# Two token groups through each block of w_in at the start of a fused two-layer backbone

### What does this kernel compute?

```python
def mixer_ab(h, w_in, v_g, s_w, s_b, w_out):
    z = h @ w_in
    u, v, g_a, x_b, g_b = jnp.split(z, [A_W, 2 * A_W, 3 * A_W, 3 * A_W + B_W], axis=-1)
    v = layer_norm(v, v_g).reshape(bsz, L // CHUNK, CHUNK, A_HEADS, A_HEAD_DIM)
    sv = jnp.einsum('bnphc,hqp->bnqhc', v, s_w) + s_b.T[:, :, None]
    y_a = u * sv.reshape(bsz, L, A_W) * jax.nn.silu(g_a)
    ...
    f = jnp.real(jnp.fft.fft2(xb, axes=(1, 3), norm='ortho')).astype(h.dtype).reshape(bsz, L, B_W)
    y_b = f * jax.nn.silu(g_b)
    return jnp.concatenate([y_a, y_b], axis=-1) @ w_out

# reference(): for each layer
shift, scale, gate = adaln(c[:, None, :], ada_w[layer], ada_b[layer])
h = rms_norm(x, norm_g[layer]) * (1.0 + scale) + shift
# layer 0
y = mixer_ab(h, ...); yc = mixer_ab(hc, ...)       # x and ctx: x + gate * y, ctx + gate_c * yc
# layer 1
q, k, v, g = split_c(h @ w_in)                     # rotary, windowed attention with a sink
y = (o * jax.nn.silu(g)) @ w_out_c[i]
x = x + gate * y
# at the end
return rms_norm(x, final_g)
```

### What was edited?

Eight output buffers serve `xb` and eight serve `gb` in the first two groups; later tiles use three as before. In `S1` the norms and transposes of the second group come ahead of the first projection, then `xb` of both groups, `gb` of both groups, and the rest group by group. The norm of the third group moves from the `xb` steps of the second to its `v` steps. Transposes of the first group and parts of `modT` run between the adaLN slices; ScalarE applies the modulation to half of the first group. The loads of `w_in` wait for the last adaLN slice and for the seventh tile of x, and blocks 1 and 4 change places.

```diff
+    xbo += [b.t("xbo%d" % i, [128, 512], BF16) for i in range(3, 7)]
+    sgo += [a.t("sgo%d" % i, [128, 512], BF16) for i in range(3, 7)]
+    usc_at = (r.at + 31) // 32 * 32
+    b = Map(nc, usc_at, 2048)
+    xbo.append(b.t("xbo7", [128, 512], BF16))
+    sgo.append(b.t("sgo7", [128, 512], BF16))
+    out_slot = lambda i: i if i < 8 else i % 3
+    out_prev = lambda i: max([j for j in range(i) if out_slot(j) == out_slot(i)], default=None)
...
+        main = [("norm", 4)]
+        for j in range(5, 8):
+            main += [("norm", j), ("nx", j - 1)]
+        main += [("nx", 7)] + [("turn", (1, h)) for h in range(4)] + [("xb", j) for j in range(8)]
+        main += [("gb", (m, j)) for m in range(2) for j in range(4)] + [("swT", 0)]
+        for m in range(2):
             for j in range(4):
-                main += [("xb", 4 * m + j)] + ([("norm", 4 * m + 4 + j)] if 0 < m < 7 else [])
+                main += [("v", 4 * m + j)] + ([("vc", 4 * m + j - 1)] if j else []) + ([("norm", 8 + j)] if m else [])
+            for h in range(4):
+                main += [("ga", (m, h)), ("u", (m, h))]
+                main += [("vc", 4 * m + 3)] if h == 0 else [("mix", (m, h - 1))]
+                main += [("nx", 8 + 2 * h), ("nx", 9 + 2 * h)] if m and h < 2 else []
+                main += [("turn", (2, j)) for j in ((), (0,), (1,), (2, 3))[h]] if m else []
+            main.append(("mix", (m, 3)))
...
+                t = 4 * m + 4 + j
+                main += [("xb", 4 * m + j)] + ([("norm", t)] + ([("nx", t - 1)] if j else []) if m < 7 else [])
+            for j in range(4):
+                main += ([("nx", 4 * m + 7)] if m < 7 and j == 0 else []) + [("v", 4 * m + j), ("gb", (m, j)), ("vc", 4 * m + j)]
             for h in range(4):
-                main += [("norm", 4 + j) for j in (2 * h, 2 * h + 1)] if m == 0 and h < 2 else []
-                main += ([("turn", (m + 1, h))] if 0 < m < 7 else []) + [("ga", (m, h)), ("u", (m, h))]
...
-        out, at = [("norm", t) for t in range(4)] + [("turn", (0, h)) for h in range(4)], 0
-        for part, lo, hi in ((gates, 25, 31), (part1, 40, 113), (part2, 122, 197), (part3, 197, 200), (part4, 232, 246)):
-            out += main[at:lo]
+        work = [i for i, s_ in enumerate(main) if s_[0] not in ("norm", "nx", "vc", "turn", "swT")]
+        out, at = [("norm", t) for t in range(4)], 0
+        for part, lo, hi in ((gates, 16, 22), (part1, 28, 83), (part2, 91, 148), (part3, 148, 150), (part4, 174, 184)):
+            out += main[at:work[lo]]
             for i in range(lo, hi):
-                out.append(main[i])
+                out += main[work[i]:work[i + 1]]
                 out += part[(i - lo) * len(part) // (hi - lo):(i - lo + 1) * len(part) // (hi - lo)]
-            at = hi
+            at = work[hi]
...
-    WIN0 = (3, 1, 4, 2, 0)
+    WIN0 = (3, 4, 1, 2, 0)
...
+            if cb == 6:
+                e.wait_ge(*C.at("identB", 0))
+                for j in range(4):
+                    e.wait_ge(*C.at("xn", j))
+                for kp in range(4):
+                    turn_pair(("turn", 0, kp), 4, xn, (2 * kp, 2 * kp + 1), 512, (4, 5, 6, 7))
+            ada(0, cb, (0, 1))
+            if cb > 0:
+                modT_of(0, mod0, (cb - 1,), 2)
+        modT_of(0, mod0, (7,), 2)
...
+            if (w, k) == ("norm", 4):
+                for kp in (2, 3):
+                    z, n = P.of(("turn", 0, kp))
+                    e.wait_ge(*C.at("mods", (0, 0)))
+                    e.wait_ge(*P.filled(("turn", 0, kp)))
+                    for i, kk in enumerate((2 * kp, 2 * kp + 1)):
+                        o = e.activation(out=hT[0][:, kk, :], in_=P.b[z][:, i * 512:(i + 1) * 512], func=AF.Identity,
+                                         scale=AB[0][:, 0, kk:kk + 1], bias=AB[0][:, 0, 8 + kk:9 + kk])
+                    o.then_inc(P.free[z], 1)
...
-                if k >= 3:
-                    e.wait_ge(*C.at("stx", k - 3))
+                if out_prev(k) is not None:
+                    e.wait_ge(*C.at("stx", out_prev(k)))
                 e.wait_ge(*P.filled((w, k)))
-                e.copy(out=xbo[k % 3][:], in_=P.f[z][:]).then_inc(P.free[z], 1)
+                e.copy(out=xbo[out_slot(k)][:], in_=P.f[z][:]).then_inc(P.free[z], 1)
                 e.wait_ge(*P.emptied((w, k)))
-                e.dma_start(out=d_xb.ap()[k * 128:(k + 1) * 128, :], in_=xbo[k % 3][:]).then_inc(*C.landed("stx", k, k % 3))
+                e.dma_start(out=d_xb.ap()[k * 128:(k + 1) * 128, :], in_=xbo[out_slot(k)][:]).then_inc(*C.landed("stx", k, out_slot(k)))
...
-        e.wait_ge(*C.at("aw", (0, 5)))
+        for t in range(4):
+            rstd("rstd", t, ss[t % 4], "sq")
+        e.wait_ge(*C.at("aw", ("b", 0, 7)))
+        e.wait_ge(*C.at("xl", 6))
         e.dma_start(out=ap(win, 3 * 4096, [[1, 4096]]), in_=d_win0.ap()[:, 3 * 4096:4 * 4096]).then_inc(*C.landed("wl", 3, 3))
+        for t in range(4, 8):
+            rstd("rstd", t, ss[t % 4], "sq")
+        for blk in WIN0[1:]:
+            e.dma_start(out=ap(win, blk * 4096, [[1, 4096]]), in_=d_win0.ap()[:, blk * 4096:(blk + 1) * 4096]
+                        ).then_inc(*C.landed("wl", blk, blk))
+        e.dma_start(out=ap(tabc, 0, [[1, 1024]]), in_=d_tabc.ap()).then_inc(*C.landed("tabs", "tabc", 0))
+        e.dma_start(out=fc[:], in_=d_fc.ap()).then_inc(*C.landed("tabs", "fc", 1))
+        e.dma_start(out=ap(tab1, 0, [[1, 2048]]), in_=d_tab1.ap()).then_inc(*C.landed("tabs", "tabx", 2))
+        e.dma_start(out=tab2[:], in_=d_tab2.ap()).then_inc(*C.landed("tabs", "tabi", 2))
         for w, k in S1:
-            if w == "norm":
+            if w == "norm" and k >= 8:
                 rstd("rstd", k, ss[k % 4], "sq")
-                if k == 3:
...
-                    e.wait_ge(*C.at("aw", (0, 7)))
-                    for blk in WIN0[1:]:
-                        e.dma_start(out=ap(win, blk * 4096, [[1, 4096]]), in_=d_win0.ap()[:, blk * 4096:(blk + 1) * 4096]
-                                    ).then_inc(*C.landed("wl", blk, blk))
-                    e.dma_start(out=ap(tabc, 0, [[1, 1024]]), in_=d_tabc.ap()).then_inc(*C.landed("tabs", "tabc", 0))
-                    e.dma_start(out=fc[:], in_=d_fc.ap()).then_inc(*C.landed("tabs", "fc", 1))
-                    e.dma_start(out=ap(tab1, 0, [[1, 2048]]), in_=d_tab1.ap()).then_inc(*C.landed("tabs", "tabx", 2))
-                    e.dma_start(out=tab2[:], in_=d_tab2.ap()).then_inc(*C.landed("tabs", "tabi", 2))
...
+            if (w, k) == ("adal", (0, 8)):
+                e.wait_ge(*C.at("wl", 0))
+            if (w, k) == ("cxl", 1):
+                for t in range(8, 12):
+                    e.wait_ge(*C.at("xn", t - 4))
+                    x_load(t)
+            if w == "norm" and (k < 4 or 8 <= k < NT - 4):
                 e.wait_ge(*C.at("xn", k))
                 x_load(k + 4)
```

More of the change, by code:

```diff
@@ L354, in steps_1 @@
+        for m in range(2, 8):
             for j in range(4):
-                main += [("v", 4 * m + j), ("gb", (m, j))]
+                t = 4 * m + 4 + j
+                main += [("xb", 4 * m + j)] + ([("norm", t)] + ([("nx", t - 1)] if j else []) if m < 7 else [])
+            for j in range(4):
+                main += ([("nx", 4 * m + 7)] if m < 7 and j == 0 else []) + [("v", 4 * m + j), ("gb", (m, j)), ("vc", 4 * m + j)]
             for h in range(4):
-                main += [("norm", 4 + j) for j in (2 * h, 2 * h + 1)] if m == 0 and h < 2 else []
@@ L358, in steps_1 @@
-                main += ([("turn", (m + 1, h))] if 0 < m < 7 else []) + [("ga", (m, h)), ("u", (m, h))]
-                main += [("turn", (1, j)) for j in (2 * h - 4, 2 * h - 3)] if m == 0 and h >= 2 else []
+                main += ([("turn", (m + 1, h))] if m < 7 else []) + [("ga", (m, h)), ("u", (m, h))]
                 main += [("mix", (m, h - 1))] if h else []
             main.append(("mix", (m, 3)))
-        out, at = [("norm", t) for t in range(4)] + [("turn", (0, h)) for h in range(4)], 0
@@ L506, in take, with ada @@
             return z, n
-        def ada(l, cb):
-            z, n = take(("ada", l, cb))
+        def ada(l, cb, banks=(0, 1, 2, 3, 4, 5)):
+            z, n = take(("ada", l, cb), banks)
             st = stage_of(l, cb)
-            e.wait_ge(*C.at("aw", (l, cb)))
+            e.wait_ge(*C.at("aw", ("b", l, cb)))
             e.wait_ge(*C.at("scd", l))
@@ L517, in ada, with modT_of @@
             i.then_inc(P.full[z], 1)
[L519 to L527, removed]
+        def modT_of(l, mod, cbs, bank=None):
+            if 0 in cbs:
+                modT_z.append(take(("modT", l)) if bank is None else P.take(("modT", l), bank))
+                e.wait_ge(P.free[modT_z[-1][0]], modT_z[-1][1])
+                e.wait_ge(*C.at("sell", 1))
+            z, n = modT_z[-1]
+            for cb in cbs:
+                e.wait_ge(*P.emptied(("ada", l, cb)))
+                for ch in (2 * cb, 2 * cb + 1):
```

(72 more changed lines are left out.)

26 lines of the change are left out of this document (12 added, 14 removed).

### What did one profiled run look like?

The page is one execution under the profiler, slowest core; times in us unless marked ns, Lnnn a source line. Parts: engine busy times, 40 slices in busy tenths (PEclk is TensorE's granted clock), DMA queues, the critical chain, the costliest instruction groups (busy, mean ns, idle before and its releaser), DMA issues.

```text
span 1221.7 us, 27817 instructions; the slowest of 8 cores (1201.6 to 1221.7 us)
## 1 busy us (share of the span) xinstructions
PE 1120.0 (92%) x8728; PEld 546.8 (45%) x8728; DVE 792.2 (65%) x1413; ACT 551.5 (45%) x764; POOL 406.5 (33%) x512
## 2 busy tenths in 40 slices
PE   2697899997999998899999999999999999999995
PEld 0443354543445546544444444444444444444442
DVE  0224446653454445678787888888887878888864
ACT  1013222322222116336656566565655656566563
POOL 0313135622345211034344333333433333333332
PEclk9998899998998998999999999999999999999988
DMA  8996615338482985661543445264444535445122
GB/s 256 221 207 182 224 39 169 113 109 264 164 275 74 176 208 205 195 136 36 135 113 89 108 100 131 68 137 92 102 112 90 126 81 121 110 93 104 47 72 69
DMA packets 172156, 163.48 MB, mean 134 GB/s; under 512 B 116720, under 2 KB 150896, under 8 KB 166256
## 3 DMA queue, kind: packets, MB, share of 16 engines
q1 hardware_dynamic: 160784, 141.75, 43.7%
q0 software_dynamic: 2016, 11.57, 5.8%
q10 hardware_dynamic: 9216, 8.39, 2.1%
HBM read 112.36 MB, written 33.36 MB: 119 GB/s over the span
## 4 chain that ended last, share of the span: by engine, by line
PE 74%; DMA 10%; issue 4%; DVE 4%; POOL 3%; SPq 3%; ACT 1%; ACTq 0%; DVEq 0%; POOLq 0%
PE p L778 20%; PE p L549 12%; PE p L827 9%; PE p L541 7%; PE p L768 6%; PE p L797 6%; PE p L817 5%; DMA s_ogT<-s_og 3%; DMA xb_scratch<-s_xbo 2%; DMA s_adab<-ada_b 1%; PE p L562 1%; DMA out<-s_x1t 1%; PE p L525 1%; PE p L516 1%; DMA sgb_scratch<-s_sgo 1%
## 5 line engine op out<-in xcount | busy, mean ns | idle before, releaser
L958 ACT ACTIVATE s_PT<-p 128x1024 bf16<-128x1024 f32 x316 | 307.9, 1020 | 130.8 <-PE p L797 130.8
L778 PE MATMUL p<-s_winc,s_hTl 128*128 128x512 bf16 x1280 | 293.3, 380 | 1.9 <-DVE s_hTl L1195 1.9
L778 PEld LDWEIGHTS p<-s_winc,s_hTl 128*128 128x128 bf16 x1280 | 117.6, 98 | 169.4 <-issue 41.1
L549 PE MATMUL p<-s_hT,s_win 128*128 128x512 bf16 x768 | 178.0, 380 | 3.8 <-ACT s_sga L836 1.7
L1228 DVE TENSOR_TENSOR s_PT<-s_PT,s_maskb 128x1024 bf16<-128x1024 bf16 x124 | 123.5, 996 | 30.7 <-ACT s_PT L958 30.5
L541 PE MATMUL p<-s_win,s_hT 128*128 128x512 bf16 x512 | 125.4, 396 | 7.0 <-DVE s_hT L1000 4.3
L827 PE MATMUL p<-s_wo,s_ogT 128*128 128x512 bf16 x512 | 118.6, 385 | 6.0 <-DMA s_ogT<-s_og 6.0
L1378 POOL TENSOR_TENSOR s_qr<-s_ra,s_rb 128x512 bf16<-128x512 f32 x64 | 90.2, 1410 | 92.1 <-DVE s_rb L1214 92.0
L1389 POOL TENSOR_TENSOR s_og<-s_on,s_sgl 128x512 bf16<-128x512 f32 x64 | 86.2, 1346 | 102.6 <-DVE s_on L1249 101.9
L549 PEld LDWEIGHTS p<-s_hT,s_win 128*128 128x128 bf16 x768 | 73.7, 98 | 92.2 <-issue 11.7
L768 PE MATMUL p<-s_wout,s_yTg 128*128 128x512 bf16 x480 | 112.7, 380 | 1.9 <-DMA s_yTg<-s_syb 1.9
(11 more groups left out here) (158 smaller groups left out, 1542.6 us busy)
## 6 DMA issues: line engine op xcount, KB each, us to landing
s_xt<-x SPq DMA_DIRECT2D x32, 512.0 KB, 6.7
s_x1t<-x SPq DMA_DIRECT2D x32, 512.0 KB, 4.9
out<-s_x1t SPq DMA_DIRECT2D x32, 512.0 KB, 3.0
s_awst<-ada_w SPq DMA_DIRECT2D x12, 1024.0 KB, 13.1
s_awstl<-ada_w SPq DMA_DIRECT2D x12, 1024.0 KB, 6.6
s_yTg<-yT_scratch SPq DMA_DIRECT2D x13, 512.0 KB, 5.5
s_win<-w_in_ab POOLq DMA_DIRECT2D x5, 1024.0 KB, 18.3
s_winc<-w_in_c POOLq DMA_DIRECT2D x5, 1024.0 KB, 23.7
```

What stands on the lines that cost most here:

```text
L549: i = e.matmul(out=P.f[z][:, 0:nt], lhsT=win[:, blk, k, c * 128:(c + 1) * 128], rhs=h[:, k, :], start=k == 0, stop=k == 7)
L778: i = e.matmul(out=P.f[z][:], lhsT=hT1[k % 2][:, kk, :], rhs=winc[:, blk, kk, :], start=kk == 0, stop=kk == 7)
L958: e.activation(out=PT[i % NP][:], in_=ap(P.f[z], 0, [[1, 1024]]), func=AF.Exp, scale=0.125).then_inc(P.free[z], 1)
```

### How long did it take before?

| quantity | before |
|---|---|
| time, median of 3 runs | 1215.88 us (1214.27 to 1217.97) |
| time of the profiled execution | 1223.65 us |
| span of its slowest core | 1221.7 us |
| spans of the 8 cores | 1201.6 to 1221.7 us |
| TensorE busy | 1120.0 us (92%) |
| VectorE, ScalarE, GpSimd busy | 792.2, 551.5, 406.5 us |
| mean granted TensorE clock | 0.972 to 0.978 of full speed |
| TensorE waiting for adaLN weights, 0 to 130 us | 30.9 us in 8 waits |
| products of `modT` (L525) | 48.67 us, for 6.96 us |
| issue of win's first block / of the other four | 38.84 us / from 44.61 us |
| median from issue to landing, a block of `w_in` | 18.3 us |

### Did it help?

The edit hardly moved the run time (+0.39%).

The changed kernel takes 1221.08 us (median of 6 runs, 1220.20 to 1223.27); the kernel before, 1216.97 us (median of 6 runs beside it, 1214.27 to 1222.22). The ratio is 1.0039, with a 95% interval of 1.0025 to 1.0053: the kernel became slower by 0.4%.

A forecast was written before the change was run, and what follows sets the result against it. TensorE was taken to bound the kernel where the change acts. Gains of 8 us of waits, 2 us of transposes between groups and 2 us of smaller stalls, minus 1 us, made 11 us: 1205 us, 1195 to 1216 us in 8 of 10 cases.

The forecast's parts named there:

- The change takes these waits out: TensorE's first token group: recorded waits of 1.23, 1.71, 2.75 and 2.49 us, 8.2 us together, go; counted as 8 us.
- near 62 us, as before: Start of the first projection: behind the second group's transposes, first weight block issued about 50 us, so no earlier than before.
- 2 us of smaller stalls behind, minus 1 us for the later gate loads: Behind the front: 2 us gained from smaller stalls, 1 us lost to gate loads coming later.
- that the weight loads fill: Front, before the change: stores share DMA engines with weight loads; ScalarE stands 9.76 and 9.79 us for a store to land.
- I expect to come again: TensorE's lowered clock in the first token group, costing 10.48 minus 8.79 us per 40 products, was expected again.
- Later stages are unchanged and keep the gain: Stages after the front: nothing changes there, so the 11 us gained earlier stay in the total.
- the third group's late norm opens a new stall, 15 us in all: Opposing case: x before weights delays the first block, plus this stall, giving 1220 us; slower by over 0.3% had chance 0.09.

### Why was the prediction wrong?

The prediction was 1205 us, faster with a chance of 0.77. Measured were 1221.08 us, 0.4% slower. Its direction was wrong, and the time lies above its range.

**The main cause.** The change lets TensorE run ahead into the second token group's gating steps, and there it runs into steps of ScalarE, GpSimd and VectorE that are not ready and that it now has little work to hide. Waits of TensorE from 62 to 118 us fell from 8.6 to 0.1 us, and those from 118 to 182 us rose from 4.1 to 17.8 us (means of the eight cores). The first output of the third group was taken up by ScalarE at 178.2 us instead of 172.1 us; this is what "the third group came at" means below. Three things made most of the new waits. They were undone on the chip one on top of the other, which brought the 17.8 us down to 8.6 us:

- Buffers. Four of the new `sgo` buffers share the tile that the context's norm writes, and `ya` kept three buffers. With buffers of their own for both the waits were 14.1 us and the third group came at 172.9 us; the time, 1.0013 of before (0.9979 to 1.0048), doesn't tell this from the change by itself. The rows show the `ya` store as the one that held the chain (GpSimd stood for it until 124.74 us); the two were not undone separately.
- Cover. `xb` and `gb` of the second group went to the front, and were what TensorE did beside the chains of that group's `v` steps. With own buffers and `gb` back between the `v` steps the kernel took 1211.93 us, 0.9951 of before (0.9935 to 0.9967), against 1219.08 us with own buffers alone. Four gate products of 1.07 us moved in between the `v` steps with it, so that `gb` by itself is not what was measured.
- The third group's norm and transposes sit right in front of their use. Moved early with the buffers as changed, they left the time at 1.0019 of before (1.0002 to 1.0036) and joined the waits into one of 16.1 us. Early and with own buffers, the time was 0.9960 of before (0.9940 to 0.9981), and the third group came at 166.8 us.

With all three the kernel took 1208.49 us, 0.9928 of before (0.9900 to 0.9955), and the third group came at 165.2 us. So the front's gain was real, and was handed back between 125 and 178 us. VectorE shows how a step that isn't ready holds others: the product of the second group's second `v` tile had left TensorE by 119.7 us, but its statistics ran at 129.74 us, right behind the context's norm, for which VectorE had stood 10.04 us. The trace agrees in this with the Trainium skill, "TensorE: Matmul & The Clock Gate", section "Architectural detail: the array is 16× 32×32, not 1× 128×128", that ScalarE and VectorE take their instructions strictly in order.

**Point by point.**

- *"The change takes these waits out"*: right. The 8.2 us of waits in the first group were gone, and 128 products ran without a gap from 61.95 us.
- *First projection "near 62 us, as before"*: right, 61.95 against 62.08 us, and for the reason given: it stands behind the second group's norms and transposes, for whose scaled tiles TensorE waited 10.67 us. So turning the modulation vector while the weights load saved nothing.
- *"2 us of smaller stalls behind, minus 1 us for the later gate loads"*: this is the step that failed. Behind the front the sum had a gain of 2 us and a loss of 1 us, and new waits there stood at nothing; measured was a loss of 13.7 us of waits (17.8 less 4.1 us). The prediction held TensorE's work in the second group fixed and did not ask who would supply it earlier. It took the waits away without looking at what the same engines had to do next.
- *Stores share the DMA engines "that the weight loads fill"*: right, and it should have been carried on. More buffers took the store's landing off the front's path, but did not make it earlier. In the stretch from 80 to 95 us a store of 128 KB took 30.0 us from issue to landing, up from 10.0 us, because more of them stood in line, and the context's norm now waited for one of them. The Trainium skill, "DMA: Bandwidth & Descriptors", section "Queues, rings and completion order", has each DMA engine go round the queues that have work for it, packet by packet. The trace agrees: in that stretch the queue of the loads moved 624 packets with 2.06 MB and that of the stores 625 packets with 0.57 MB. With no other queue at work a store landed in 1.7 us.
- *The lowered clock "I expect to come again"*: it came, and more often. Behind the waits the granted clock was at 0.5, that is 1.2 GHz, and 8 products took 3.57 instead of 1.89 us. The mean clock of the cores in the timed runs was 0.968, against 0.976 before. On the slowest cores it was 0.81 from 118 to 182 us, against 0.95 before, and 0.92 with all three of the above undone. Another part of the difference lies in the first 62 us (0.89 against 1.00), where the change spreads TensorE's work between the loads, and there it cost nothing that the first projection shows.
- *"Later stages are unchanged and keep the gain"*: there was no gain to keep. The loss partly disappeared later: of 6.1 us at the third group 0.7 us were left at the last `mix`. One place makes up most of it: before, TensorE waited 2.48 us for the second layer's vector, and 32 small products then took 5.7 to 7.0 us, on every core; after it did not wait, and they took 3.63 us.
- *"the third group's late norm opens a new stall, 15 us in all"*, the way named for the other side: this was nearly what happened. The two waits of the third group were 4.65 and 5.53 us. Its other half, a first weight block too late, did not happen.

**What stays open.** Of the 13.7 us of added waits 4.5 us are still there with all three undone. The times of single events come from one profiled execution of each kernel, and cores differ among each other by up to 8 us. About 1 us of the 6.1 us at the third group is work that only changed places: 8 products of the context (1.04 us) now come ahead of it. The timed medians differ by 4 us, though only 0.7 us show at the end of the first stage. Most of this gap is the profiled execution of the kernel before, which was a long one: its cores took 1212.2 us on average, against 1209.4 to 1210.0 us in the timed executions behind the ratios, while the changed kernel's took 1212.5 against 1212.9 us. Where it lost this time was not found. Without 3.5 MB of the loads the changed kernel still brought its third group 4.8 us later than the kernel before without them, and its time was still above (0.9996 against 0.9965). So full DMA engines are not the main reason why one is slower than the other; they make both later.

### What carries over to other kernels?

When a stall is taken out, follow the engine that was stalled to the next thing that it needs, and ask when each supplier is done with it at the new, earlier time. Steps moved to the front are also taken away from somewhere: see which chain of the other engines they covered. And a buffer placed in a tile that is free "now" adds its store's landing to the next writer of that tile: here ScalarE stood 2.69 us for it at the context's norm. And more buffers let an engine issue its stores sooner, but here that only moved the waiting into the queue.

### What did the runs show of the hardware?

- A store of 128 KB took a median of 30.0 us from issue to landing while the weight loads ran and other stores stood ahead of it, and 1.7 us (one store) with no other queue at work.
- With both queues full the DMA engines moved as many packets of one as of the other, 624 and 625 from 80 to 95 us, though a packet of the loads held 3.3 KB and one of the stores 0.9 KB.
- ScalarE also lost time in issuing: 11.0 us in four waits from 58 to 182 us have no releaser but the issue itself. The issues of its eleventh to sixteenth store, from 81.87 to 96.78 us, took 0.77 to 4.58 us, those before and after some 0.33 us.
- The same 32 products of two columns in float32 took 6.96 us behind a wait and 3.63 us without one.
